# Inverse blocks of 16 instead of 32 before the TensorE doublings

### Which function is being tuned?

```
L = where(strict, einsum('bnhid,bnhjd->bnhij', kb, k) * decay, 0.0)
T = triangular_solve(L + eye, eye, lower=True, unit_diagonal=True)
u = einsum('bnhij,bnhjd->bnhid', T, v * beta)
w = einsum('bnhij,bnhjd->bnhid', T, kb * exp(gc))
step: v_new = u_c - w_c @ state                      # one chunk after the other
      o_c   = q_c @ state + a_c @ v_new
      state = state * d_c + k_c.T @ v_new
```

### Which lines change?

Blocks are inverted 16 wide, on 128 partitions, by 15 sweeps. Each tile has one more doubling, 16 to 32, ahead of the one from 32 to 64: two products, two copies by ScalarE, one masked copy by VectorE, and four transposes for the new U. The `fill` counts, the place of `turn_delta`, of `score(t, 1)` and of `max_scores(t, 0)`, and the distribution of the sweeps are changed with it. The sizes of `nt_c`, `tmp_c`, `inv_c`, and the number of DMAs that gather the blocks and write the images (four each before), follow from `BASE`.

```diff
 NFT = FFN // P
 FFN_GROUPS = ((0, 8), (8, 8), (16, 6))
 HALO = TAPS - 1
-BASE = 32
+BASE = 16
 NBASE = P // BASE
 NC = NT * DN_HEADS
 
...
             keep(m_prev[:, :], [[1, P]], -1, -1)
 
             blocks = lambda a, s: a[:, :].rearrange("p (n r) -> p n r", r=2 * s)
-            parts = [(BASE, blocks(mT32, BASE)[:, :, 0:BASE], BASE), (64, blocks(mU64, 64)[:, :, 64:128], 0)]
+            parts = [(16, blocks(mT16, 16)[:, :, 0:16], 16), (32, blocks(mT32, 32)[:, :, 0:32], 32), (64, blocks(mU64, 64)[:, :, 64:128], 0)]
             for _, cells, _ in parts:
                 pool.memset(cells, 1)
             pool.drain()
...
                     act.wait_ge(full.sem, full.at(b, J_GATE + i + 1))
                     act.activation(gates[:, i, :], bank(J_GATE + i), ACT.Copy).then_inc(a_evac.sem, 1)
 
+                def keep_x0(t):
+                    act.wait_ge(x0_prod.sem, x0_prod.at(b, t + 1))
+                    act.activation(lc_x[:, :, :], m(2), ACT.Copy).then_inc(x0_ready.sem, 1)
+
+                def keep_u0(t):
+                    act.wait_ge(u0_turned.sem, u0_turned.at(b, t + 1))
+                    act.activation(lc_u[t % 2][:, :, :], m(3), ACT.Copy).then_inc(u0_ready.sem, 1)
+
                 def keep_x(t):
                     act.wait_ge(x_prod.sem, x_prod.at(b, t + 1))
                     act.activation(lc_x[:, :, :], m(2), ACT.Copy).then_inc(x_ready.sem, 1)
...
                     g, c = 4 + 2 * t, t - 2
                     split_gate(g)
                     keep_qk(t)
-                    keep_x(c)
+                    keep_x0(c)
                     if c:
                         delta_out(c - 1)
                     own_scores(t, 0)
+                    keep_u0(c)
+                    keep_x(c)
                     keep_u(c)
                     keep_x2(c)
                     own_scores(t, 1)
...
                 for c in (2, 3):
                     g = 8 + 2 * c
                     split_gate(g)
+                    keep_x0(c)
+                    delta_out(c - 1)
+                    keep_u0(c)
                     keep_x(c)
-                    delta_out(c - 1)
                     keep_u(c)
                     keep_x2(c)
                     if c == 2:
...
                     if first + count == BASE - 1:
                         last.then_inc(inverted.sem, 1)
 
+                def merge_t0(t):
+                    wait_alone(dve, y0_prod, y0_prod.at(b, t + 1))
+                    dve.copy_predicated(out=lc_t[t % 2][:, :, :], mask=each_head(mT16[:, :]), data=m(3)
+                                        ).then_inc(t0_merged.sem, 1)
+
                 def merge_t(t):
                     wait_alone(dve, y_prod, y_prod.at(b, t + 1))
                     dve.copy_predicated(out=lc_t[t % 2][:, :, :], mask=each_head(mT32[:, :]), data=m(3)
...
 
                     split(b, U_GATE + g + 2)
 
-                for t, (n0, n1, n2, n3) in enumerate(((4, 4, 6, 4), (4, 4, 5, 0))):
-                    g, first = 4 * t, 18 * t
+                for t, (n0, n1, n2, n3) in enumerate(((3, 3, 2, 0), (3, 2, 2, 0))):
+                    g, first = 4 * t, 8 * t
                     split_gate(g)
                     sink_column()
                     max_scores(t, 0)
...
                     if c:
                         out_gated(c - 1)
                     sink_column()
+                    merge_t0(c)
+                    max_scores(t, 0)
                     merge_t(c)
                     residual(c)
-                    max_scores(t, 0)
                     max_scores(t, 1)
                     if t < NT - 1:
                         prepare(b, t + 1, 0)
...
                     g = 8 + 2 * c
                     split_gate(g)
                     out_gated(c - 1)
+                    merge_t0(c)
                     merge_t(c)
                     residual(c)
                     if c == 2:
...
                         last = pe.matmul(out[:, h, :], lhs(h), rhs(h), start=True, stop=True)
                     last.then_inc(done.sem, 1)
 
-                def level_x(t):
+                def level_x0(t):
 
                     pe.wait_ge(s_ready.sem, s_ready.at(b, t))
                     if t == 0 and b == 0:
                         pe.wait_ge(ada_read, 8)
                     pe.wait_ge(tri_loaded[t % 2].sem, tri_loaded[t % 2].at(b, 48 * (t // 2 + 1)))
-                    each(m(2), lambda h: lc_nt[t % 2][:, h, :], lambda h: lc_t[t % 2][:, h, :], x_prod)
-
-                def level_y(t):
-
-                    pe.wait_ge(x_ready.sem, x_ready.at(b, t + 1))
-                    each(m(3), lambda h: lc_u[t % 2][:, h, :], lambda h: lc_x[:, h, :], y_prod)
-
-                def keys_state(t):
-
+                    each(m(2), lambda h: lc_nt[t % 2][:, h, :], lambda h: lc_t[t % 2][:, h, :], x0_prod)
+
+                def level_y0(t):
+
+                    pe.wait_ge(x0_ready.sem, x0_ready.at(b, t + 1))
+                    if t:
+                        turn_delta(t - 1)
+                    each(m(3), lambda h: lc_u[t % 2][:, h, :], lambda h: lc_x[:, h, :], y0_prod)
+
+                def level_x(t):
+
+                    pe.wait_ge(t0_merged.sem, t0_merged.at(b, t + 1))
+                    for h in range(DN_HEADS):
+                        last = pe.transpose(m(3)[:, h, :], lc_t[t % 2][:, h, :], ident[:, :])
+                    last.then_inc(u0_turned.sem, 1)
                     if t:
                         pe.wait_ge(dn_saved.sem, dn_saved.at(b, t))
+                    each(m(2), lambda h: lc_nt[t % 2][:, h, :], lambda h: lc_t[t % 2][:, h, :], x_prod)
+
+                def level_y(t):
+
+                    pe.wait_ge(x_ready.sem, x_ready.at(b, t + 1))
+                    pe.wait_ge(u0_ready.sem, u0_ready.at(b, t + 1))
+                    each(m(3), lambda h: lc_u[t % 2][:, h, :], lambda h: lc_x[:, h, :], y_prod)
+
+                def keys_state(t):
+
                     each(m(2), lambda h: dn_cols(4 + h, t), lambda h: state[:, h, :], ks_prod)
 
                 def level_x2(t):
...
                 for t in (2, 3):
                     c = t - 2
                     turn_attention(t)
+                    level_x0(c)
+                    fill(6)
+                    level_y0(c)
+                    score(t, 0)
+                    fill(4)
                     level_x(c)
                     fill(6)
-                    if c:
-                        pe.wait_ge(x_ready.sem, x_ready.at(b, c + 1))
-                        turn_delta(c - 1)
                     level_y(c)
-                    score(t, 0)
                     keys_state(c)
-                    fill(10)
+                    fill(6)
+                    score(t, 1)
                     level_x2(c)
-                    score(t, 1)
-                    fill(10)
+                    fill(8)
                     level_u(c)
-                    fill(8)
+                    fill(6)
                     solve(c)
-                    fill(8)
+                    fill(6)
                     turn_probs(t)
                     delta_products(c)
                     fill(3)
                     attend(t)
                     fill(3)
-                for c, waits in ((2, (4, 8, 8, 10, 8, 10)), (3, (0, 5, 5, 5, 4, 5))):
+                for c, waits in ((2, (4, 8, 8, 10, 8, 10)), (3, (0, 5, 4, 4, 4, 4))):
                     fill(waits[0])
+                    level_x0(c)
+                    fill(waits[1] // 2)
+                    level_y0(c)
+                    fill(waits[1] - waits[1] // 2)
                     level_x(c)
-                    fill(waits[1])
-                    pe.wait_ge(x_ready.sem, x_ready.at(b, c + 1))
-                    turn_delta(c - 1)
+                    fill(waits[2] // 2)
                     level_y(c)
                     keys_state(c)
-                    fill(waits[2])
+                    fill(waits[2] - waits[2] // 2)
                     level_x2(c)
                     fill(waits[3])
                     level_u(c)
```

More of the change, by code:

```diff
@@ L269, in layer_program @@
     ones = sb("ones", [P, P])
-    mT32, mU64 = sb("mT32", [P, P], i8), sb("mU64", [P, P], i8)
+    mT16, mT32, mU64 = sb("mT16", [P, P], i8), sb("mT32", [P, P], i8), sb("mU64", [P, P], i8)
     ident_r = sb("ident_r", [P, P], fp32r)
@@ L402, in layer_program @@
                              "x2_prod", "x2_ready", "up_prod", "u_merged")]
+    x0_prod, x0_ready, y0_prod, t0_merged, u0_turned, u0_ready = [
+        sig(s, NT) for s in ("x0_prod", "x0_ready", "y0_prod", "t0_merged", "u0_turned", "u0_ready")]
     z_prod, v_ready, kv_prod, s_ready = (sig("z_prod", NT), sig("v_ready", NT), sig("kv_prod", NT), sig("s_ready", NT, 1))
@@ L577, in _ @@
             pool.memset(neg_first[:, :], -1e30)
-            for t in (mT32, mU64):
+            for t in (mT16, mT32, mU64):
                 pool.memset(t[:, :], 0)
@@ L1807, in level_x @@
                     pe.wait_ge(tri_loaded[t % 2].sem, tri_loaded[t % 2].at(b, 48 * (t // 2 + 1)))
```

(7 more changed lines are left out.)

### What did one profiled run look like?

One profiled execution on the slowest core, in us unless ns is written; L12 is line 12 of the kernel. 1 busy time (PEld: TensorE's weight loads), 2 busy tenths in 40 slices (PEclk: granted clock), 3 DMA queues, 4 the chain that ended last, 5 costly groups with the idle time before them and its releaser, 6 DMA issues.

```text
span 3275.9 us, 45907 instructions
## 1 busy us (share of the span) xinstructions
PE 3110.2 (95%) x18920; PEld 2741.0 (84%) x18920; DVE 1696.1 (52%) x2588; ACT 1223.8 (37%) x1953; POOL 138.4 (4%) x128
## 2 busy tenths in 40 slices
PE   3999999999999998999999999899999999989999
PEld 3887787889988778898889778888988977879898
DVE  5776465434466654444355745444436574543343
ACT  2554433232255543322235544332224554432222
POOL 1000001000000001000000000100000000010000
PEclk9999999999999999999999999999999999989999
DMA  6343243232433323333343333233334332323333
GB/s 255 119 139 113 76 172 135 97 103 91 133 99 107 108 93 97 108 98 103 95 125 115 93 114 110 81 97 103 102 97 130 123 104 87 116 71 91 100 93 97
DMA packets 137201, 359.65 MB, mean 110 GB/s; under 512 B 38176, under 2 KB 46496, under 8 KB 135328
## 3 DMA queue, kind: packets, MB, share of 16 engines
q1 hardware_dynamic: 128544, 348.32, 33.8%
q10 hardware_dynamic: 8448, 8.39, 0.7%
HBM read 327.30 MB, written 29.36 MB: 109 GB/s over the span
## 4 chain that ended last, share of the span: by engine, by line
PE 85%; DVE 6%; ACT 3%; DMA 2%; DVEq 1%; issue 1%; SPq 1%; POOL 1%; ACTq 0%
PE gb L1606 41%; PE gb L1623 28%; PE gb L1927 5%; PE mb L1799 3%; PE gb L1656 2%; PE mb L1572 1%; DVE tmp_c L1340 1%; DMA lc_u<-scratch_u 1%; DVE inv_c L1343 1%; PE mb L1771 1%; PE mb L1713 1%; DMA w_raw<-in_wstream 1%; PE mb L1846 0%; PE mb L1847 0%; ACT n_scr L670 0%
## 5 line engine op out<-in xcount | busy, mean ns | idle before, releaser
L667 ACT ACTIVATE w_hi<-w_raw 128x1024 fp32r<-128x1024 f32 x492 | 520.8, 1059 | 1231.5 <-PE gb L1606 633.0
L1046 DVE TENSOR_TENSOR w_lo<-w_raw,w_hi 128x1024 fp32r<-128x1024 f32 x492 | 599.6, 1222 | 583.6 <-ACT w_hi L667 578.7
L1606 PE MATMUL gb<-h_hi,w_hi 128*128 128x512 f32 x2256 | 891.2, 395 | 0.3 <-DVE w_lo L1046 0.3
L1606 PE MATMUL gb<-h_lo,w_hi 128*128 128x512 f32 x2256 | 886.6, 393 | 0.0
L1606 PE MATMUL gb<-h_hi,w_lo 128*128 128x512 f32 x2256 | 886.5, 393 | 0.0
L1606 PEld LDWEIGHTS gb<-h_hi,w_hi 128*128 128x128 f32 x2256 | 426.5, 189 | 89.8 <-issue 3.3
L1606 PEld LDWEIGHTS gb<-h_hi,w_lo 128*128 128x128 f32 x2256 | 426.3, 189 | 89.7 <-issue 1.5
L1606 PEld LDWEIGHTS gb<-h_lo,w_hi 128*128 128x128 f32 x2256 | 426.3, 189 | 87.7 <-issue 1.8
L1623 PE MATMUL gb<-w_hi,hid_hi 128*128 128x256 f32 x1408 | 398.8, 283 | 0.0
L1623 PE MATMUL gb<-w_lo,hid_hi 128*128 128x256 f32 x1408 | 398.5, 283 | 0.0
L1623 PE MATMUL gb<-w_hi,hid_lo 128*128 128x256 f32 x1408 | 398.5, 283 | 0.0
(11 more groups left out here) (281 smaller groups left out, 4130.9 us busy)
## 6 DMA issues: line engine op xcount, KB each, us to landing
w_raw<-in_wstream SPq DMA_DIRECT2D x492, 512.0 KB, 3.6
ada_buf<-in_ada_w SPq DMA_DIRECT2D x11, 2048.0 KB, 9.7
xs<-in_x SPq DMA_DIRECT2D x16, 512.0 KB, 4.6
x<-in_x SPq DMA_DIRECT2D x4, 2048.0 KB, 9.6
out<-x ACTq DMA_DIRECT2D x16, 512.0 KB, 5.1
scratch_nt<-st_nt SPq DMA_DIRECT2D x16, 256.0 KB, 2.5
scratch_at<-st_at SPq DMA_DIRECT2D x16, 256.0 KB, 2.9
scratch_kd<-st_kd SPq DMA_DIRECT2D x16, 256.0 KB, 3.1
```

Of the source, the lines that this page charges most:

```text
L667: act.activation(w_hi[s][:, :], w_raw[s][:, :], ACT.Copy).then_inc(w_high.sem, 1)
L1046: dve.tensor_tensor(w_lo[s][:, :], w_raw[s][:, :], w_hi[s][:, :].bitcast(fp32), ALU.subtract).then_inc(w_ready.sem, 1)
L1606: last = pe.matmul(bank(j), w, r, start=(i == 0), stop=(i == n - 1))
```

### How long did it take before?

| | |
|---|---|
| median of three runs | 3279.3 us (3279.08 to 3279.82) |
| profiled execution, its own time | 3277.59 us |
| its span | 3275.9 us |
| TensorE matmul busy | 3110.2 us, 95% |
| VectorE busy | 1696.1 us, 52% |
| ScalarE busy | 1223.8 us, 37% |
| GpSimd busy | 138.4 us, 4% |
| granted TensorE clock, mean | 0.982 |

### What happened to the run time?

The kernel now needs 1.4% more time.

| | before | after |
|---|---|---|
| median | 3279.2 us (3278.99 to 3279.82) | 3325.0 us (3323.57 to 3326.93) |
| profiled span | 3275.9 us | 3325.2 us |
| TensorE matmul busy | 3110.2 us | 3147.6 us |
| VectorE busy | 1696.1 us | 1653.5 us |
| ScalarE busy | 1223.8 us | 1233.9 us |

The kernel became slower by 45.8 us, ratio 1.014 (95% interval 1.0122 to 1.0157). The forecast was 3312 us, 3297 to 3328. VectorE lost 43 us of busy time, TensorE gained 37, and most of the rest lies in TensorE's waits. The two profiled executions lie 49.3 us apart, a little more than the medians, so sums over the traces come out a few us larger.

A forecast was written before the change was run, and what follows sets the result against it. The prediction took TensorE to bound the kernel: 3279.3 us, less 18 for shorter waits, plus 37 of added TensorE work and 14 of added waits, gives 3312 us, with a range of 3297 to 3328 us.

The forecast's parts named there:

- The bottleneck: Whole kernel: TensorE, busy 95% of the span, bounds it; VectorE time saved counts only where a TensorE wait shrinks.
- The gain from fewer sweeps: Softmax normalising behind VectorE's sweeps: about 2.8 us a block less waiting in tile 1 and 0.9 us in tile 0.
- The images: Load of the U image: images leave earlier, which removes TensorE's wait of 0.8 us a block.
- TensorE's added work: New doubling on TensorE: two product groups and one of transposes, 2.3 us a tile, 37 us over 16 tiles, none hidden.
- The longer chain: Delta tiles: smaller fills and a chain longer by two products, a copy and a merge add 3 to 4 us a block, 14 us in all.
- The two that were named: Within those 14 us: longer waits for t_o in delta tiles 2 and 3, and a later merge of U beside tiles 0 and 1.

### Why was the prediction nearly right, and where its steps missed?

**The main cause.** TensorE bounds the kernel, and the change moves part of the inversion from VectorE, which had time, to TensorE. With the inversion at 16 alone (and no doubling from 16 to 32) the kernel took 3257.5 us against 3280.1 before, 22.6 us faster. The whole change took 3325.0 us against 3279.2. The doubling on TensorE, with the longer chain and the new order around it, therefore costs about 68 us, and the shorter inversion pays back 23. In the traces of these two kernels, whose spans lie 69 us apart, that is 40 us more TensorE work at full clock (3076.2 to 3116.5), 4 us lost to a lower clock, and 26 us more waiting (145.6 to 171.2). Of the 45.8 us by which the change is slower, 19.5 go with the eight extra image writes of each block: with those alone left out it lies 26.3 us above the kernel before.

**The bottleneck.** The prediction said that TensorE's own work and its few waits decide, and that time saved on VectorE counts only where such a wait shrinks. That was right: VectorE's busy time fell by 43 us, and the kernel became slower all the same.

**The gain from fewer sweeps.** The prediction took away 2.8 and 0.9 us a block, some 15 us in all, for scores normalised late. TensorE's wait for the scores fell by 19.1 us, and a wait of 1.5 us for `pT` (the transposed softmax weights), which the prediction didn't name, went too. The mechanism held. In the trace of before, the softmax's reciprocals stood behind sweeps of VectorE and released ScalarE 2.8 us late. After, ScalarE goes from its exponentials to the normalising (L823) at once:

```profile
1084.18 0.20 ACT L815 ACTIVATION_READ_ACCUMULATOR sc<-sc,a_mx 128x1 f32 x1
1084.38 2.45 ACT L823 ACTIVATE sc<-sc,a_sm 128x128 f32<-128x128 f32 x8
```

**The images: the step that failed.** The inverted blocks go out to images of T and of its transpose U in DRAM and are loaded from there. The prediction said that the images leave earlier and that the wait of 0.8 us a block for the load of U disappears. It grew, from 3.7 to 16.3 us over the four blocks. The images did leave earlier, by 2.1 us against the transposes of the scores in the second block, but TensorE, no longer held up by the scores, moved up with them: from the first write to its arrival at the product that needs the loads it took 13.7 us instead of 13.2. Meanwhile twice as many writes stand in SyncE's queue ahead of the loads, 0.49 us each and 1.58 us for one, so that 10.1 us lie between the first write and the first load instead of 6.6. That is what the prediction left out. With only four of the eight diagonal blocks written, the kernel was 19.5 us faster than the change, with that wait at 0.7 us. This one step was forecast as 3 us of gain and is 12.6 us of wait: 15.6 us off, more than the 13 us by which the forecast of 3312 us was short, before the low clock behind the wait is counted.

The Trainium skill says in "Trainium Kernel Development and Optimization", Key Constraints, that issuing from several engines concurrently "only saves the sequencer's issue time". In this trace one queue started its writes 0.49 us apart; no run here wrote from a second queue, so what that would save isn't shown.

**TensorE's added work.** 37 us were forecast, 2.3 us a tile for two groups of products and four transposes, and no wait was to hide them. Busy time rose by 37.4 us, and by 41.1 us when the part lost to the clock is taken out of both kernels. That no wait hides any of it was wrong in part. When the same number of products was added to the kernel before, without a new copy or merge, 32.3 us of work cost 21.5 us of time, since the wait for `t_o` (the gated output of the previous tile) fell from 12.7 to 4.1 us. When three quarters of the two new product groups were taken out of the kernel after, 22.6 us of work went and the time fell by 11.1 us, since the wait for `t_o` grew from 19.1 to 27.1 us and 4.1 us more were lost to the clock.

**The longer chain.** 14 us of new waits were forecast, as the fills are cut up and a tile's chain gets longer by two products, their copies and a merge. The two that were named came, the one for `t_o` up by 6.4 us, as half of the gate matmuls that covered it now stand behind it, and the one for the merged U by 12.6 us, with 2.8 us in three small ones: 22 us. Two other orders hardly changed the time. With ScalarE's copy of the second scores moved ahead it lay 3.6 us below the change. With the merge of U moved ahead too its wait went from 14.3 to 1.7 us, but the wait for the new values rose from 1.2 to 10.0 us, and the time lay 2.6 us below the change. Neither difference is clear of the noise of such runs. That fits a serial chain that is longer than the work between its steps, but longer fills in those places weren't tried.

**How near the number was, and why.** The forecast was a rise of 33 us; the medians rose by 45.8 us and the profiled spans by 49.3. In the traces the terms missed by 15.6 us for the images, 8 for the chain and 4 for TensorE's work, all too low, while the scores and `pT` gave 6 us more than forecast and 4 us less was lost to the clock, a term that the forecast didn't have. Of those 4 us, 3.0 stand near 64 us of the span, far ahead of the changed stage, where the profiled execution of the kernel before ran at a granted clock of 0.50 and that of the kernel after at 1.00. So errors of opposite sign cancelled in part, and that the time, near the upper end, still fell within 3297 to 3328 us was partly luck.

**What stays open.** The inversion alone and the doubled products together come to about the time of before, and the change is 47 us above that. In the traces these 47 us are about 33 us of waits, 6 us of clock and 8 us of work, more than the doubled products had. How much of the waits comes from the added steps, how much from fills cut in two and how much from the moved turn of `t_o` wasn't separated. The extra 8 us of work lie in groups that stand apart among other matmuls, which the doubled products didn't; that this is their cause is argued, not shown.

### What carries over to other kernels?

Work moved from an engine with spare time to the one that bounds costs more than its own busy time, as its steps lengthen the chain: here 68 us for 40 us of work. The time that the donor saves is worth only the waits that it shortens: here about 23 us. When a block size is halved, count the DMAs that it doubles: writes in one queue started one after the other, 0.48 us apart at 64 KB and 0.49 us at 16 KB, and where a critical load stood behind them, the bounding engine paid. A wait removed early in a stage brings the engine sooner to the next one, so look at what the next step waits for before booking the gain: the images that left earlier gained only 0.5 us on TensorE's arrival, and with U merged early 12.6 us of one wait came back as 8.8 us of another.

### What did the runs show of the hardware?

In the kernel after, the idle stretch of 3.67 us ahead of the first product of delta tile 0 was followed by a granted clock of 0.57 over 4 us, with eight records in 2.04 us instead of 1.06. Without that wait the clock stayed at 1.00 in the same stage:

```profile
1085.00:1101.00 16.00, 16.00 (x99) 12.48 (x99) 8.89 (x18) 5.54 (x9) 0.00 (x0) 1.00 0.79 245
1101.00:1105.00 4.00, 4.00 (x32) 3.74 (x31) 1.52 (x4) 1.20 (x2) 0.00 (x0) 1.00 0.08 28
```

(windows of the kernel with half of the image writes; the 1.00 behind the busy times is the clock). So the wait of 3.67 us cost about half as much again, 3.93 x (1 - 0.57) = 1.7 us, as an estimate from these windows, and removing 15.6 us of waits gave back 6.6 us. Such sums need care: with the inversion alone the clock took 7.9 us less than before, but 3.0 of them lie near 64 us, where the profiled execution of the kernel before ran at 0.50 and that one at 1.00, far ahead of the changed stage. The Trainium skill's page "TensorE: Matmul & The Clock Gate", Part 1, describes the low clock as a default state that is throttled until activity releases it; the trace agrees, with 0.57 behind the idle stretch and 1.00 after the next busy one.

A sweep's instruction on VectorE took 0.23 us for 64 elements on 128 partitions and 0.42 us for 256 elements on 64 (the timelines of the two kernels):

```profile
1058.88 0.23 DVE L1354 TENSOR_TENSOR tmp_c<-nt_c,inv_c 128x64 f32<-128x64 f32 x1
```

```profile
1060.85 0.42 DVE L1340 TENSOR_TENSOR tmp_c<-nt_c,inv_c 64x256 f32<-64x256 f32 x1
```

A quarter of the elements in a row took over half of the time. In the second block 62 such instructions of 0.34 us on average became 30 of 0.21 us, so halving their number saved more than their width did. The Trainium skill's page "VectorE: DVE Perf Modes", in its section on the TRN2 errata, gives (N+151)/0.96 ns for a float32 `tensor_tensor` add; as an estimate from that, 64 elements take 0.22 us and 256 take 0.42 us. Both rows, which are the sweeps' multiplications, agree, and the adds behind them took the same 0.23 and 0.42 us.
